# Hybrid decoder block: the eight products of the state-in table made by VectorE instead of GpSimd

### Which function is being tuned?

```python
def rmsnorm(x, g):
    y = x * lax.rsqrt(jnp.mean(x * x, axis=-1, keepdims=True) + EPS)
    return y * g

def s5_mixer(u, a_re, a_im, log_dt, b_re, b_im, c_re, c_im, d_skip, w_glu, b_glu):
    # abar = exp(a * dt), f = (abar - 1) / a, bb = f * b     (complex, 64 groups x 64 states x 16)
    # st[t] = abar * st[t-1] + bb @ u[t];  y = Re(c @ st) + d_skip * u
    ...
    vg = jax.nn.gelu(y)
    return vg * jax.nn.sigmoid(vg @ w_glu + b_glu)

for l in range(DEPTH):          # DEPTH = 1, BATCH = 4, SEQ = 2048, D_MODEL = 2048
    mod = (jax.nn.silu(c) @ w_mod[l] + b_mod[l])[:, None, :]
    sh1, sc1, gt1, sh2, sc2, gt2 = jnp.split(mod, N_MOD, axis=-1)
    h = rmsnorm(x, g_mix[l]) * (1.0 + sc1) + sh1
    u, q, k, v = jnp.split(h @ w_in[l], [1024, 2048, 3072], axis=-1)
    y_ssm = s5_mixer(u, ...)
    y_att = dilated_attention(q, k, v, positions)      # three dilations, 8 heads of 128
    y = jnp.concatenate([rmsnorm(y_ssm, g_ssm_out[l]), rmsnorm(y_att, g_attn_out[l])], axis=-1)
    x = x + gt1 * (y @ w_out[l])
    h = rmsnorm(x, g_ffn[l]) * (1.0 + sc2) + sh2
    x = x + gt2 * ((jax.nn.silu(h @ w_gate[l]) * (h @ w_up[l])) @ w_down[l])   # 5632 wide
return rmsnorm(x, g_final)
```

### Which lines change?

VectorE makes the four products of each half block itself, into the same scratch, just ahead of the sum and the difference. GpSimd has no products left and only issues transfers in the loop. The semaphore `m_mul` goes.

```diff
--- before.py
+++ after.py
@@ -839,9 +839,9 @@
         vgd = nc.dram_tensor("vgd", [8, 8, 16, 8, 128], BF16).ap()
         m_in, m_bc, m_uw, m_ur, m_tp, m_vw, m_vr, s_wgl = (sem(n) for n in ("m_in", "m_bc", "m_uw", "m_ur", "m_tp", "m_vw", "m_vr", "s_wgl"))
         m_wu = [sem("m_wu%d" % i) for i in range(2)]
-        (m_px, m_pool, m_dt, m_mag, m_ang, m_sin, m_setup, m_bst, m_mul, m_add, m_tab, m_rot, m_mgt, m_proj, m_uT, m_tr, m_trc, m_K, m_V, m_vfree, m_X,
+        (m_px, m_pool, m_dt, m_mag, m_ang, m_sin, m_setup, m_bst, m_add, m_tab, m_rot, m_mgt, m_proj, m_uT, m_tr, m_trc, m_K, m_V, m_vfree, m_X,
          m_y, m_gelu) = (sem("m_" + n) for n in (
-             "px", "pool", "dt", "mag", "ang", "sin", "setup", "bst", "mul", "add", "tab", "rot", "mgt", "proj", "uT", "tr", "trc", "K", "V", "vfree", "X",
+             "px", "pool", "dt", "mag", "ang", "sin", "setup", "bst", "add", "tab", "rot", "mgt", "proj", "uT", "tr", "trc", "K", "V", "vfree", "X",
              "y", "gelu"))
         hview = hT[:].rearrange("p a b -> p (a b)")
         vgT = hview[:, 0:8192].rearrange("p (k t) -> p k t", k=8)
@@ -924,20 +924,7 @@
             for ct in range(2):
                 pool.wait_ge(m_proj, 4 * (ct + 1))
                 load(ct + 2)
-            pool.wait_ge(m_setup, 1)
-
-            def products(ct, part):
-
-                if ct > 0:
-                    pool.wait_ge(m_add, 4 * (ct - 1) + part + 1)
-                i0 = 4 * ct + 2 * part
-                a = [t[:, i0:i0 + 2, 0:16].unsqueeze(3).to_broadcast([128, 2, 16, 16]) for t in AKrev]
-                x = [t[:, i0:i0 + 2, :].unsqueeze(2).to_broadcast([128, 2, 16, 16]) for t in Bn]
-                for k, (u, v) in enumerate(((0, 0), (1, 1), (0, 1), (1, 0))):
-                    pool.tensor_tensor(out=mul[part][k][:, 0:512].rearrange("p (i k c) -> p i k c", i=2, c=16), in0=a[u], in1=x[v], op=ALU.mult).then_inc(m_mul, 1)
             for ct in range(8):
-                products(ct, 0)
-                products(ct, 1)
                 if ct < 7:
                     mod_load(pool, 9 + ct)
                 if 1 <= ct < 5:
@@ -1140,7 +1127,12 @@
             def sums(ct, part):
                 if part < 2:
                     m = mul[part]
-                    dve.wait_ge(m_mul, 8 * ct + 4 * part + 4)
+                    i0 = 4 * ct + 2 * part
+                    f = [t[:, i0:i0 + 2, 0:16].unsqueeze(3).to_broadcast([128, 2, 16, 16]) for t in AKrev]
+                    x = [t[:, i0:i0 + 2, :].unsqueeze(2).to_broadcast([128, 2, 16, 16]) for t in Bn]
+                    for k, (u, w) in enumerate(((0, 0), (1, 1), (0, 1), (1, 0))):
+                        c.then(dve.tensor_tensor(out=m[k][:, 0:512].rearrange("p (i k c) -> p i k c", i=2, c=16), in0=f[u], in1=x[w], op=ALU.mult))
+                    c.settle()
                     if ct > 0:
                         dve.wait_ge(m_tr, 6 * (ct - 1) + part + 1)
                     v = [m[k][:, 0:512].rearrange("p (i x) -> p i x", i=2) for k in range(4)]
```

### What did one profiled run look like?

How to read it: one execution, slowest core, us unless ns; L and a number is a source line. 1 busy time by engine, 2 the same in 40 slices (tenths; PEclk the granted TensorE clock), 3 DMA queues, 4 the chain that set the end, 5 groups by cost and what they waited for, 6 DMA issues and landing times.

```text
span 2250.8 us, 28505 instructions; the slowest of 8 cores (2222.4 to 2250.8 us)
## 1 busy us (share of the span) xinstructions
PE 1819.9 (81%) x10320; PEld 869.5 (39%) x10320; DVE 797.5 (35%) x1227; ACT 617.9 (27%) x1083; POOL 463.9 (21%) x447
## 2 busy tenths in 40 slices
PE   1548889896994555755378889999999999999987
PEld 0124455543452222322134334444444444344433
DVE  7367344403451388888246611000000100000013
ACT  1047366614563233433243310000000000011012
POOL 1000323212321053243143410000000000142340
PEclk8669999998997777877689989999999999999999
DMA  9994543217865667768865399555555542934635
GB/s 201 170 222 136 71 57 29 20 26 97 100 94 79 83 100 117 113 114 152 167 170 131 92 144 128 75 75 75 75 76 75 75 84 75 163 56 77 108 57 140
DMA packets 270314, 230.72 MB, mean 103 GB/s; under 512 B 90432, under 2 KB 248640, under 8 KB 263520
## 3 DMA queue, kind: packets, MB, share of 16 engines
q0 software_dynamic: 207216, 149.96, 47.7%
q1 hardware_dynamic: 62960, 78.93, 13.0%
HBM read 345.61 MB, written 23.10 MB: 164 GB/s over the span
## 4 chain that ended last, share of the span: by engine, by line
PE 63%; DMA 13%; DVE 11%; issue 5%; ACT 3%; POOL 2%; SPq 2%; POOLq 0%; DVEq 0%; another core or an unknown queue 0%; ACTq 0%
PE ps L1751 27%; PE ps L1755 12%; PE ps L664 5%; DMA wbig<-w_mod 5%; DMA hT<-w_mod 5%; PE ps L654 4%; PE ps L1243 3%; DVE yT L1158 3%; PE ps L173 3%; PE ps L1593 2%; SPq L861 1%; DMA yT<-w_down 1%; DVE CAst L1161 1%; DVE Pt L603 1%; PE ps L704 1%
## 5 line engine op out<-in xcount | busy, mean ns | idle before, releaser
L1751 PE MATMUL ps<-yT,hT 128*128 128x512 bf16 x2816 | 610.4, 380 | 1.5 <-ACTq L141 1.5
L1751 PEld LDWEIGHTS ps<-yT,hT 128*128 128x128 bf16 x2816 | 276.1, 98 | 335.5 <-issue 4.9
L1755 PE MATMUL ps<-yT,actT 128*128 128x512 bf16 x1248 | 277.1, 384 | 11.5 <-DMA yT<-w_down 11.5
L1704 DVE TENSOR_TENSOR actT<-ps,sg 128x512 bf16<-128x512 f32 x88 | 60.9, 692 | 553.9 <-PE ps L1751 553.9
L1683 ACT ACTIVATE sg<-ps 128x512 f32<-128x512 f32 x88 | 52.5, 597 | 547.7 <-PE ps L1751 547.7
L1755 PEld LDWEIGHTS ps<-yT,actT 128*128 128x128 bf16 x1248 | 122.7, 99 | 164.0 <-issue 20.6
L664 PE MATMUL ps<-hT,wkqs 128*128 128x512 bf16 x768 | 176.3, 384 | 0.0
L1243 PE MATMUL ps<-hT,wu 128*128 128x512 bf16 x512 | 128.8, 414 | 37.0 <-ACT uT L976 25.2
L360 POOL TENSOR_TENSOR spare<-spare,sinT 128x512 f32<-128x512 f32 x48 | 61.0, 1270 | 340.5 <-ACT spare L417 340.5
L654 PE MATMUL ps<-wbig,hT 128*128 128x512 bf16 x512 | 119.9, 395 | 5.9 <-DMA wbig<-w_in 4.1
L1430 POOL DMA_DIRECT2D hT<-w_gate x22 | 25.3, 1149 | 467.1 <-PE ps L1751 454.4
(11 more groups left out here) (293 smaller groups left out, 2414.5 us busy)
## 6 DMA issues: line engine op xcount, KB each, us to landing
wbig<-w_mod POOLq DMA_DIRECT2D x16, 2048.0 KB, 17.8
hT<-w_gate POOLq DMA_DIRECT2D x22, 1024.0 KB, 9.5
hT<-w_up POOLq DMA_DIRECT2D x22, 1024.0 KB, 13.7
yT<-w_down POOLq DMA_DIRECT2D x39, 512.0 KB, 11.3
hT<-w_mod POOLq DMA_DIRECT2D x8, 2048.0 KB, 31.7
wkqs<-w_in POOLq DMA_DIRECT2D x16, 512.0 KB, 9.8
yT<-xb SPq DMA_DIRECT2D x8, 1024.0 KB, 8.2
hT<-xb SPq DMA_DIRECT2D x32, 256.0 KB, 5.5
```

The costliest lines, as they stand in the source:

```text
L1704: dve.tensor_tensor(out=actT[:, f, hc * 512:(hc + 1) * 512], in0=ps[4 + n % 4], in1=sg[n % 2][:], op=ALU.mult).then_inc(f_act, 1)
L1751: mm = pe.matmul(ps[bank], lhsT=wt[:, kt, f2 * 128:(f2 + 1) * 128], rhs=h2T[:, kt, tsl], start=(kt == 0), stop=(kt == KT - 1))
L1755: return pe.matmul(ps[tt], lhsT=actT[:, 4 * fb + fi, tt * 128:(tt + 1) * 128], rhs=wdslot(11 * dc + fb)[:, fi, :], start=(fb == 0 and fi = ...
```

### What were the times without the change?

| | us |
|---|---|
| time before, median of three | 2254.47 (2253.64 to 2257.02) |
| the profiled execution's own time | 2252.31 |
| its span, slowest core (core 3) | 2250.8 |
| spans of the eight cores | 2222.4 to 2250.8 |
| PE, DVE, ACT, POOL busy over the span | 1819.9, 797.5, 617.9, 463.9 |

### Faster or slower?

Run time went down by 0.81%.

The kernel after takes 2236.65 us (median) against 2255.29 us for the kernel before, measured beside it; the ratio is 0.9919, 95% interval 0.9901 to 0.9937, so 14 to 22 us less, 18.6 by the medians. A few runs in which the cores of one die ran at a lower clock lift some medians further down; there the ratio is the number to go by.

What follows compares the result with a forecast made beforehand. VectorE's work from first sum to last CAst, once per block, bounds the state-space stage; 17.1 us gained in blocks 0 to 6 less 2.7 in block 7 nets 14.4, giving 2240 us, range 2233 to 2248.

Steps and rivals of the forecast that it cites:

- VectorE's stretch: State-space stage, VectorE from first sum to last CAst, once per block: bounds the stage, about 19.1 us in all blocks after.
- hold: GpSimd's products hold VectorE up: a 128x1088 pair took 10.71 us against 2.49 alone, block 0's table multiply 5.07 against 0.67.
- What the products cost: Eight new products in each block's VectorE work, 0.60 us apart: 4.8 us, with two settles about 5.0.
- The sum: State-space stage: 17.1 us gained in blocks 0 to 6, about 2.7 lost in block 7, net 14.4 us.
- Block 0: First block of the state-space stage: VectorE's work falls from 24.3 to 19.1 us, a gain of 5.2.
- Block 5: State-space stage, like block 6: gains only 0.1 to 0.2 us, as both engines had shared the time.
- The end of the stage: Block 7: loses 5.0 us, scan ends at 1086.3 against T's transfer landing at 1083.6, so about 2.7 shows.
- The rival: Blocks 1 to 4: the wu transfer's issue causes the 8 us holds, each 5 us longer, 2271 us; slower given 0.04.

### Why was the prediction right?

**What set the pace.** The state-space stage goes over eight blocks. The prediction took VectorE's stretch, its work from the first state-in operation of a block to the last state-out sum, for what each block costs. It does set the pace: with the stretch of blocks 1 to 4 shortened by 2.8 us, the blocks went from 37.6 to 38.1 us down to 34.3 to 35.9, and with VectorE's products left out, to 30.1 to 30.9.

**Main cause.** The gain is the time for which VectorE no longer waits for GpSimd's SBUF reads. The 32 products of 128x1088 took 79.7 us before and 39.9 after, while the 64 products that VectorE took over cost 39.8 us of its time; on top of that the 16 sums behind them went from 23.3 to 20.7 us, and one table multiply from 5.07 to 0.67. In each of blocks 1 to 4, 8.0 to 8.2 us of hold on a pair of 128x1088 products went and 5.3 us of products came. With VectorE making the products and GpSimd making them again into a scratch that nothing reads, the kernel was 1.0101 times as long as before, 23 us above the kernel before and 41 above the kernel after. With GpSimd filling that scratch with zeros instead, for 7.6 us a block, it was 0.9975 of before, and the operations with two SBUF inputs kept their length (2.49 us for a pair that products had stretched to 7.29 or 10.71). So what holds operations with two SBUF inputs is GpSimd's products, which read SBUF, and not fills, which only write it. The Trainium skill, page "SBUF — State Buffer", section "Who interferes with whom", says that the second input of such an instruction comes through a read interface that GpSimd uses too, so that it contends with GpSimd's reads and not with its writes; the traces agree in both directions. The page also calls the pair of interfaces an exclusive lock, kept for the whole instruction; this case shows more than that: one product of 1.28 us took 9.51, through eight GpSimd products in a row.

**What the products cost.** They were priced at eight times 0.60 us and two waits, 5.0 us a block. The timeline after has four in 2.47 us and stretches of 18.9 us in block 0 and 19.2 in the others; 19.1 was expected. That this fits so well is in part luck. Without the products the stretch is 13.9 us, so they cost 5.3, and the 14.1 us of block 7, to which the 5.0 was added, held one TENSOR_SCALAR of 0.69 us (0.43 elsewhere) beside the issue of a transfer on GpSimd. In the time of the kernel they cost a little less: leaving them out of seven blocks shortened the stage by 24.3 us, where 32.5 had been expected (30 for six blocks, 2.5 for the last).

**The sum.** It stated 17.1 us gained in blocks 0 to 6 and 2.7 lost in block 7, net 14.4. On the profiled core blocks 0 to 6 gained 19.2 and block 7 with the stage's end lost 2.6 (53.7 to 56.3 us), net 16.6; by the median of the cores the stage gained 16.2. The kernel gained 18.6 by the medians, with an interval of 14 to 22. The stretches themselves shrank by 16.5 us in blocks 0 to 6. The other 2.7 lie behind them. Block 0 gained 6.1 and not 5.2, in part since the small multiply behind its last sum had been held as well (1.13 us before, 0.27 after) and lay outside the stretch that was counted. The rest went with TensorE's clock in the piece from the last sum to the next row, which the sum had put at no change. Block 5 gained 1.6 and not 0.1: this piece took 16.3 us at a granted clock of 0.75 before and 14.8 at 0.83 after. Blocks 1 and 2 gained 3.6 and 3.4 and not 3.0 and 2.8 (15.4 and 15.2 us at 0.80 before, 14.7 and 14.5 at 0.88 after). Block 3 gained 1.8 and not 3.0 (15.1 us at 0.82 before, 16.1 at 0.79 after). 2.0 us more were gained ahead of the stage, where the change does nothing; why is not known.

**The end of the stage.** Block 7 was to lose 5.0 us on VectorE and show 2.7 of them, since a transfer had been the last to arrive there before. VectorE's part of it did grow by 5.1 us (28.4 to 33.5 from the row to its last copy), the chain of waits now runs through VectorE and no longer through that transfer, and 2.6 us showed.

**The rival.** The prediction's way to a slower kernel was that the issue of the transfer into `wu`, the weights of a later projection, held VectorE, for 2271 us. After the change the issue still falls within a pair of wide products in block 1 (840.03, in 839.63 to 842.12) and 1.07 us ahead of one in block 4, and both pairs take 2.49 us.

**What it did not see.** It had the price by block, with a hold of 8 us in blocks 1 to 4 and engines that share the time in blocks 5 and 6, but took it as fixed as long as GpSimd makes the products. It depends on where they meet VectorE. With GpSimd making all products, begun behind VectorE's sums, the kernel before fell to 0.9951; with its products only put ahead of the issue of the transfer into `wu`, to 0.9942, most of what the change gained (0.9919). Within the state-space stage this last order was even the shorter one, 295.4 us against 298.0 after the change and 314.2 before. Moving the work to VectorE was one way of ending the hold, and not the only one.

### What carries over to other kernels?

Before work goes to GpSimd to relieve VectorE, look in the timeline for VectorE operations with two SBUF inputs that take longer than the same form elsewhere, and lay GpSimd's instructions beside them: here 8.1 us of help cost 8.2 us of hold for work that VectorE does in 5.3. A group's mean (2531 ns) beside its minimum (1278 ns) gives it away, here in the kernel before (shortest, median and longest in ns):

```profile
L1158 DVE TENSOR_TENSOR yT<-AKs,Cs x32: 1278/1293/9511, 803.4 to 1064.9; 128x1088 f32<-128x1088 f32 x32
```

Where the work has to stay on GpSimd, try another place for it first; and if an engine's busy time rises or falls by more than the moved instructions, ask what had been stretched.

### What did the runs show of the hardware?

- One VectorE operation of 1.28 us was held for 9.51 us, through a burst of eight GpSimd products that ran at full speed (8.12 us for eight). In the kernel before this came 32 times, in blocks 1 to 4 on all eight cores, with the burst begun 0.03 to 0.24 us behind the start of a wide pair (two 128x1088 products). With GpSimd's products made again beside VectorE's, in bursts of four, it came 16 times, with the burst begun between 0.01 us ahead of such a start and 0.27 us behind it; the held operation took 5.2 to 5.5 us, so the hold ended with the four. In block 0 of the kernel before, a table multiply was held for 5.07 us on seven of the eight cores.
- In other encounters the engines took turns: eight products in 10.4 to 15.2 us, VectorE operations of 0.43 us in 1.10, of 0.69 in 1.36, wide pairs of 2.49 in 3.2 to 4.2. Bursts that began behind the state-in sums or within a state-out sum did so, and so did eight bursts of four that began 0.28 us behind the start of a wide pair. In all the held pairs the issue of a transfer on GpSimd stood directly ahead of the burst; some bursts that took turns had it too. Whether a hold needs this issue besides the place is open.
- GpSimd fills hold VectorE's TENSOR_SCALAR operations (0.43 to 1.12 and 1.55 us) and leave those with two SBUF inputs alone. GpSimd's products slow both kinds.
- GpSimd needs 1.04 us for a 128x512 product that VectorE starts every 0.60 us.
